# Normalizing and transposing x in a hybrid decoder step: scaling rows on VectorE instead of multiplying by diagonal matrices on TensorE

## The edit

VectorE scales the rows of each tile into one of two row buffers. TensorE transposes them against the identity, one instruction for a block, with no diagonal. VectorE copies the lower four blocks of a tile to `xnT` as before, in one instruction; ScalarE copies the upper four, in one instruction for each block, with the gain as the scale. In ScalarE's order the copies of tile j-1 stand behind the square and the root of tile j. The states are transposed after tile 3 instead of after tile 4. The banks' waits are split into one semaphore for each copying engine.

```diff
-        diag = row_buf[0][:, 0:J * P].rearrange("p (j t) -> p j t", j=J)
+        s_xnU = sem("s_xnU")
 # ScalarE
+            def upper_half(j):
+                r = rows[j]
+                act.wait_ge(s_tx, 2 * j + 2)
+                act.wait_ge(s_small, 1)
+                for m in range(HALF):
+                    last = act.activation(out=xnT[:, HALF + m, j * P:j * P + r], in_=ps[:, 2 * (j % 2) + 1, m * P:m * P + r],
+                                          func=ACT.Copy, scale=gmixT[:, HALF + m:HALF + m + 1])
+                last.then_inc(s_xnU, 1)
...
+                if j:
+                    upper_half(j - 1)
+            upper_half(J - 1)
 # VectorE
             def scale_of(j):
+                r = rows[j]
                 dve.wait_ge(s_ss, 2 * j + 3)
                 link(dve.reciprocal(ss[:, 2, j:j + 1], ss[:, 1, j:j + 1]))
-                dve.tensor_scalar(diag[:, j, :], ident[:], ss[:, 2, j:j + 1], None, ALU.mult).then_inc(s_xr, 1)
+                if j >= 2:
+                    dve.wait_ge(s_tx, 2 * j - 2)
+                dve.tensor_scalar(row_buf[j % 2][0:r, :], h[0:r, j, :], ss[0:r, 2, j:j + 1], None, ALU.mult).then_inc(s_xr, 1)
...
-                for half in range(2):
-                    ks = slice(HALF * half, HALF * half + HALF)
-                    dve.wait_ge(s_tx, 2 * j + half + 1)
-                    dve.tensor_tensor(xnT[:, ks, j * P:j * P + r],
-                                      ps[:, 2 * (j % 2) + half, :].rearrange("p (k t) -> p k t", k=HALF)[:, :, 0:r],
-                                      gmixT[:, ks].unsqueeze(2).to_broadcast([P, HALF, r]), ALU.mult).then_inc(s_xnT, 1)
+                dve.wait_ge(s_tx, 2 * j + 1)
+                dve.tensor_tensor(xnT[:, 0:HALF, j * P:j * P + r], ps[:, 2 * (j % 2), :].rearrange("p (k t) -> p k t", k=HALF)[:, :, 0:r],
+                                  gmixT[:, 0:HALF].unsqueeze(2).to_broadcast([P, HALF, r]), ALU.mult).then_inc(s_xnT, 1)
 # TensorE
+            def states():
+                pe.wait_ge(s_state, 16 * 4)
+                pe.wait_ge(s_small, 1)
+                for c in range(G):
+                    pe.transpose(ps[:, 6, 32 + c * TAPS:32 + (c + 1) * TAPS], cw_rows[:, c * P:(c + 1) * P], ident[0:TAPS, 0:TAPS])
...
             for j in range(J):
                 r = rows[j]
                 pe.wait_ge(s_xr, j + 1)
                 for half in range(2):
                     if j >= 2:
-                        pe.wait_ge(s_xnT, 2 * j - 3 + half)
+                        pe.wait_ge((s_xnT, s_xnU)[half], j - 1)
                     for m in range(HALF):
                         k = HALF * half + m
-                        last = pe.matmul(ps[:, 2 * (j % 2) + half, m * P:m * P + r], lhsT=h[0:r, j, k * P:(k + 1) * P], rhs=diag[0:r, j, 0:r],
-                                         start=True, stop=True)
+                        last = pe.transpose(ps[:, 2 * (j % 2) + half, m * P:m * P + r], row_buf[j % 2][0:r, k * P:(k + 1) * P], ident[0:r, 0:r])
                     last.then_inc(s_tx, 1)
+                if j == J - 2:
+                    states()
 # the states' transposes behind this loop are gone
-            pe.wait_ge(s_xnT, 2 * J)
+            pe.wait_ge(s_xnT, J)
+            pe.wait_ge(s_xnU, J)
```

More of the change, by code:

```diff
@@ L1109, in turn @@
                     last.then_inc(done, 1)
+            def states():
[3 more added lines that the diff above has]
+                    pe.transpose(ps[:, 6, 32 + c * TAPS:32 + (c + 1) * TAPS], cw_rows[:, c * P:(c + 1) * P], ident[0:TAPS, 0:TAPS])
+                    n = NB * PB
+                    pe.transpose(ps[:, 4, c * n:(c + 1) * n], sp_rows[:, c * P:(c + 1) * P], ident[0:n, 0:n])
+                    n = NB // 2 * CB
+                    for a in range(2):
+                        last = pe.transpose(ps[:, 5 + 2 * a, c * n:(c + 1) * n], sc_rows[:, a, c * P:(c + 1) * P], ident[0:n, 0:n])
+                last.then_inc(s_tsmall, 1)
             for j in range(J):
```

## What the kernel has to compute

```python
def rmsnorm(x, g):
    xf = x.astype(jnp.float32)
    y = xf * lax.rsqrt(jnp.mean(xf * xf, axis=-1, keepdims=True) + RMS_EPS)
    return (y * g.astype(jnp.float32)).astype(x.dtype)

def trunk(x, ...):
    xn = rmsnorm(x, g_mix[l])
    proj = xn @ w_in[l]
    y_pool, nb_pool = pool_mix(proj[..., :POOL_CH], pool_buf[l], ...)
    y_conv, nb_conv = conv_mix(proj[..., POOL_CH:], conv_buf[l], ...)
    h = x + jnp.concatenate([y_pool, y_conv], axis=-1) @ w_out[l]
    x = h + moe(rmsnorm(h, g_moe[l]), ...)      # top 4 of 32 experts
    return rmsnorm(x, g_final), new_pool, new_conv
```

## Baseline

| | before |
|---|---|
| device time, median of 3 (lowest to highest) | 1437.86 us (1437.61 to 1438.53) |
| device time of the profiled execution | 1438.18 us |
| its span in the profile | 1435.6 us |
| TensorE busy (matmul) | 1375.2 us, 96% |
| VectorE busy | 1252.4 us, 87% |
| ScalarE busy | 917.2 us, 64% |
| chain that ended last, TensorE's share | 88% |

### Profiler output for the unedited kernel

The page is one execution under the profiler, slowest core; times in us unless marked ns, Lnnn a source line. Parts: engine busy times, 40 slices in busy tenths (PEclk is TensorE's granted clock), DMA queues, the critical chain, the costliest instruction groups (busy, mean ns, idle before and its releaser), DMA issues.

```text
span 1435.6 us, 18418 instructions
## 1 busy us (share of the span) xinstructions
PE 1375.2 (96%) x6236; PEld 1102.8 (77%) x6236; DVE 1252.4 (87%) x987; ACT 917.2 (64%) x655; POOL 237.5 (17%) x154
## 2 busy tenths in 40 slices
PE   7998996999999999999999999999999999999974
PEld 6774455878888888888888888888888888888861
DVE  3879667989999999999999999999999999999957
ACT  2102353777777777777777777777777777777742
POOL 1325000101111111111111111111111111111100
PEclk9999997999999999999999999999999999999997
DMA  9402116899999999999999999999999999999918
GB/s 299 123 30 95 26 48 252 349 369 351 368 367 378 368 367 366 374 366 370 372 364 363 368 375 367 362 366 369 369 365 362 367 377 360 371 364 369 363 59 320
DMA packets 100783, 452.73 MB, mean 315 GB/s; under 512 B 13114, under 2 KB 25946, under 8 KB 66763
## 3 DMA queue, kind: packets, MB, share of 16 engines
q1 hardware_dynamic: 89056, 426.37, 76.2%
q0 software_dynamic: 9776, 19.70, 3.7%
q10 hardware_dynamic: 1931, 6.40, 1.3%
HBM read 446.30 MB, written 22.33 MB: 326 GB/s over the span
## 4 chain that ended last, share of the span: by engine, by line
PE 88%; DVE 5%; issue 3%; DMA 1%; POOL 1%; ACT 1%; DVEq 0%; ACTq 0%; SPq 0%; POOLq 0%
PE ps L1326 70%; PE ps L1146 4%; PE ps L1175 4%; DVE w_lo L827 2%; PE ps L1319 2%; PE ps L1311 2%; PE ps L1338 2%; PE ps L1363 1%; DVE ps L778 1%; PE ps L1120 1%; PE ps L1241 1%; DMA ring<-choice_rows_dram 1%; DVE h L1083 1%; PE ps L1406 0%; DVE h L1072 0%
## 5 line engine op out<-in xcount | busy, mean ns | idle before, releaser
L827 DVE TENSOR_TENSOR w_lo<-ring,w_hi 128x2048 fp32r<-128x2048 f32 x192 | 435.4, 2289 | 43.3 <-ACT w_hi L564 42.0
L827 DVE TENSOR_TENSOR w_lo<-ring_more,w_hi 128x2048 fp32r<-128x2048 f32 x192 | 435.4, 2289 | 41.0 <-ACT w_hi L564 39.5
L564 ACT ACTIVATE w_hi<-ring_more 128x2048 fp32r<-128x2048 f32 x192 | 364.6, 1916 | 113.6 <-PE ps L1326 113.6
L564 ACT ACTIVATE w_hi<-ring 128x2048 fp32r<-128x2048 f32 x192 | 364.8, 1916 | 105.6 <-PE ps L1326 105.5
L1326 PE MATMUL ps<-w_hi,x_hi 128*128 128x512 f32 x992 | 265.3, 389 | 0.0
L1326 PE MATMUL ps<-w_hi,x_lo 128*128 128x512 f32 x992 | 265.2, 389 | 0.0
L1326 PE MATMUL ps<-w_lo,x_hi 128*128 128x512 f32 x992 | 265.1, 389 | 0.0
L436 POOL DMA_INDIRECT choice_rows_dram<-y_sb,row_cur x32 | 89.8, 2806 | 931.1 <-issue 869.0
L1326 PEld LDWEIGHTS ps<-w_lo,x_hi 128*128 128x128 f32 x992 | 186.2, 188 | 38.7
L1326 PEld LDWEIGHTS ps<-w_hi,x_lo 128*128 128x128 f32 x992 | 186.2, 188 | 38.7
L1326 PEld LDWEIGHTS ps<-w_hi,x_hi 128*128 128x128 f32 x992 | 186.0, 188 | 38.8 <-DVE w_lo L827 0.2
(11 more groups left out here) (229 smaller groups left out, 995.3 us busy)
## 6 DMA issues: line engine op xcount, KB each, us to landing
ring<-in_w_gate_up_dram SPq DMA_DIRECT2D x128, 1024.0 KB, 8.1
ring_more<-in_w_gate_up_dram SPq DMA_DIRECT2D x128, 1024.0 KB, 7.9
ring<-in_w_down_dram SPq DMA_DIRECT2D x64, 1024.0 KB, 6.4
ring_more<-in_w_down_dram SPq DMA_DIRECT2D x64, 1024.0 KB, 6.1
ring<-in_w_in_dram SPq DMA_DIRECT2D x12, 512.0 KB, 8.0
wout<-in_w_out_dram SPq DMA_DIRECT2D x1, 4096.0 KB, 14.8
ring<-choice_rows_dram SPq DMA_DIRECT2D x4, 1024.0 KB, 12.8
ring_more<-choice_rows_dram SPq DMA_DIRECT2D x4, 1024.0 KB, 15.4
```

Of the source, the lines that this page charges most:

```text
L564: act.activation(out=w_hi[:, c0 % PARTS, :], in_=raw(c0), func=ACT.Copy).then_inc(s_hi, 1)
L827: dve.tensor_tensor(w_lo[:, c0 % PARTS, :], raw(c0), w_hi[:, c0 % PARTS, :].bitcast(F32), ALU.subtract).then_inc(s_lo, 1)
```

## Expected

The prediction took ScalarE's in-order queue to bound the start of the projection: some 0.6 us later, plus 1.5 us for a slow TensorE pace, together about +2.1 us. That gave 1440.0 us, range 1437.0 to 1443.0.

## Measured

About level: a run takes 0.27% more time than it did.

| | before | after |
|---|---|---|
| device time, median of 20 (lowest to highest) | 1438.2 us (1436.1 to 1439.95) | 1442.39 us (1437.35 to 1444.29) |
| ratio, 95% interval | | 1.0027 (1.0021 to 1.0034) |
| device time of the profiled execution, its span | 1438.18, 1435.6 us | 1444.23, 1442.3 us |
| mean granted TensorE clock of that execution | 0.983 | 0.978 |
| instructions of TensorE | 6236 | 6196 |

The change made the kernel slower by 4.2 us, 0.27%, although TensorE executes 40 instructions fewer. The times of after lie in two groups: 17 executions took 1441.5 to 1444.3 us, and three took 1437.35 to 1437.76 us; in those three the mean granted clock was 0.983, as before, and in the others 0.977 to 0.978, but for one at 0.982.

What follows compares the result with a forecast made beforehand.

Steps and rivals of the forecast that it cites:

- The limit moves from TensorE to ScalarE's queue: Turns of x: halving TensorE's 80 instructions would free about 6 us, but ScalarE's squares, roots and copies would become the limit.
- ScalarE's period: ScalarE's square, square root and four scaled copies for each tile: about 2.5 us a tile.
- The four copies: ScalarE's four 128-column copies with a scale, for each tile: about 1.1 us.
- The price of the queue alone: Start of the projection, delayed by ScalarE's queue: near 24 us, some 0.6 us later than before.
- VectorE's scaling: Scaling ahead of the turns, grown from 128 to 1024 elements: 0.287 us becomes about 1.2 us.
- the clock's term: Gaps between tiles may keep TensorE at its slow pace through the states and into the projection: 1.5 us added.
- strongest other side: TensorE slow for all turns and some 5 us of the projection: about 1442.5 us; slower by over 0.2% had chance 0.33.
- That the start of the projection moves the end: TensorE's projection runs 62 us without a gap, so whatever moves its start moves the end by the same amount.
- That no gain above 0.2% was to be had: Such a gain needs the projection to start before 20.6 us, which ScalarE's queue forbids; chance of faster 0.07.

## Looking back

### Why the prediction had the direction right and the size too small

I forecast 1440.0 us, 2.1 us more than before, in a range from 1437.0 to 1443.0 that took in a lost clock; measured were 1442.39 us, 4.2 us more. The time lies in the range, but the outcome that I gave the largest chance, within 0.2%, did not come; the 0.33 for slower did.

**The cause.** A turn is here the eight transposes of one tile of x on TensorE. In the changed kernel ScalarE squares tile j only after it has copied tile j-2, and those copies wait for TensorE's turn. TensorE therefore idles 1.9 and 1.3 us before tiles 2 and 3, its granted clock falls from 1.00 to 0.50 (2.4 to 1.2 GHz) near 18.2 us, and it comes back only near 31.8 us, in the projection. With only that idle time filled by transposes that nobody reads, the kernel took 1437.63 us against 1437.45 of before on the same chip (ratio 0.9988 to 1.0006), and the clock held at 1.00. Each figure taken against before on its own chip, the fall of the clock costs 4.2 - 0.2 = 4.0 us, give or take some 1.5 us by the two intervals: the loss, as far as the times can tell.

The profiles of the changed and the filled kernel show where it is paid. Tile 3 is turned in 1.97 instead of 1.09 us. The states (the transposes of the cached states and taps) take 4.1 us from the first transpose to tile 4 instead of 2.5. From there the projection comes 2.2 instead of 1.8 us later, and its first four chunks take 64.8 instead of 62.3 us. That is 0.9 + 1.6 + 0.4 + 2.5 = 5.4 us at the fallen clock. A load of small vectors, ahead of the first scaling, came 0.6 us later besides, so the four chunks end 6.0 us later; the two spans differ by 5.3 us. These two executions lie further apart than the medians.

The Trainium skill, "TensorE: Matmul & The Clock Gate", section "HAM oscillation — how this bites in real kernels", tells of a kernel whose bursts of matmuls are parted by waits for a DMA and start each time at the half clock. This trace agrees that waits between bursts can cost the clock, 0.50 from 20 to 30 us; here they were for ScalarE and VectorE, at 1.9 and 1.3 us shorter than the 3 to 5 us that the section draws for its DMA, and the clock fell once.

**The limit moves from TensorE to ScalarE's queue: right.** Halving TensorE's instructions would have freed some 6 us if TensorE had stayed the limit; even with the clock held, the projection started only 0.2 us earlier than before. ScalarE's period was predicted as 2.5 us a tile; its copies start at 12.67, 15.08 and 17.47 us, 2.4 us apart. The four copies were put at 1.1 us and took 1.1.

**The price of the queue alone: somewhat too high, its sign open.** I had the projection start 0.6 us later than before at an unchanged clock. With the idle time filled, and so the clock held, it started 0.2 us earlier in the traces, at 23.35 against 23.51 us, although the load of small vectors came 0.9 us later there. The time was that of before within its interval, -1.7 to +0.9 us.

**VectorE's scaling: mis-sized, on the path.** I took 1.2 us for 1024 elements, in proportion to the 0.287 us for 128 beyond a fixed part; it took 0.754 us. The Trainium skill, "VectorE: DVE Perf Modes", section "The perf-mode tier table (the rule you actually need)", gives `tensor_scalar` on float32 in SBUF twice the rate of `tensor_tensor`. The traces agree: additions of two 1024-element tensors took 1.2 us here. A scaling stands twice in the chain of waits ahead of the projection, before the first turn and before tile 3's, so the error made the forecast start some 0.9 us too late, while the clock's term below was too small: the two misses partly cancel in the forecast time, and that is luck.

**The clock's term: the step that failed.** I added 1.5 us for a slow pace that "may" last into the projection, as a mean of a kept and a lost clock. Measured were 4.0 us. The strongest other side that I had named, slow through all the turns and for some 5 us of the projection, gave 1442.5 us, and the median is 1442.39. Its 5 us came true: the projection runs from 26.8 to 31.8 us at the half clock and loses 2.5 us there. Its path did not quite: TensorE did not stay slow, but turned tile 2 at the fast pace, in 1.10 us, and only then fell back, so part of the agreement is luck. By time and mean clock 3 of 20 executions, at 1437.35 to 1437.76 us, kept the clock: 13.6 us at half of it take 0.005 from the mean, which is 0.983 in those three and 0.978 in most others. The pace of the first tiles in the kernel before gave the price of a slow stretch ahead: 11 instructions in 2 us against 21. I had it in hand and gave the likelier branch too little weight.

**That the start of the projection moves the end: right within 1.4 us.** In the profiles of the changed kernel and of the five kernels tried besides, the span differed from that of before by the shift of the end of the first four chunks, to within 1.4 us.

**That no gain above 0.2% was to be had: the reason holds only for this order.** I said that ScalarE's queue forbids a projection start before 20.6 us. As the change was written it does. With ScalarE's five squares put in front of its copies, and nothing else changed, the projection started at 19.94 us and the median was 1435.91 us against 1437.42 of before, not clear of the noise (0.9978 to 1.0005); two of its eleven executions took over 1441 us. With the copies given back to VectorE it started at 19.64 us, and the kernel took 1434.94 us, 0.17% less than before (0.9974 to 0.9992). Neither median reached 0.2%. Held against the filled kernel, which keeps the clock too, ScalarE's copies hide 1437.63 - 1434.94 = 2.7 us, and their order alone, each kernel taken against before on its chip, 0.2 + 1.5 = 1.7 us. So the change has a gain in it, which ScalarE's queue first hides and then, through the clock, turns into a loss.

**What was ruled out, and what stays open.** The transposes of the states ahead of the last tile are not the cause: with them behind it, as before the change, the clock fell as well and the kernel took 1441.13 us against 1437.45 of before. Nor is it the halved work of TensorE alone: with VectorE copying, the work is as short and the clock holds. Nor does the clock fall because transposes took the place of products: the work that held it in the filled kernel was transposes too. ScalarE's copies in the kernel before, with TensorE's work not halved, cost 1441.37 - 1437.42 = 3.95 us; in the trace of that kernel some 1.8 us are the later start of the projection at an unchanged clock, and 1.5 us come from about 3.4 us at the half clock. What tells a pattern of gaps that loses the clock from one that keeps it stays open: that kernel's gaps up to the states were no longer than 0.8 us, and its clock fell near 24.2 us, when TensorE had been busy without a gap since 21.06 us; the kernel with VectorE's copies had a gap of 0.95 us and kept its clock.

### What to carry to other kernels

When a change takes work from an engine whose clock depends on being busy, price two branches, clock kept and clock lost, and take the lost one's price from the stretch of the trace that already runs at the half pace; a mean of both is a time that none of the 20 executions showed. In an in-order queue, put what feeds the other engines (here the squares and roots of all tiles) ahead of what waits for them (the copies): the same instructions in another order moved the projection's start from 26.82 to 19.94 us, of which 1.2 us are a load of small vectors that came earlier. To test a suspected clock, fill the idle time with work that nobody reads and see whether the time comes back.

### What the runs showed that I had not expected

In the changed kernel TensorE's granted clock fell after gaps of less than 2 us, and came back only after the projection had run for about 5 us without a break. In the first stretch the clock's column reads 1.00 while TensorE completes 11 instructions in 2 us, the slow pace: the first turn takes 1.98 us under a reading of 1.00, tile 3's turn 1.97 us under 0.50, and tile 2's 1.10 us. So the column is no guide ahead of its first change; the count of instructions is.

The small vectors' load, for which the first scaling waits, ends its wait at 7.64 us in the profile before, at 9.11 us in the profile after, and between 7.50 and 8.52 us in the other runs, with the same loads issued ahead of it. That scatter of 1.6 us passes into the start of the turns, and is a part of why the profiles of two kernels differ by more than their medians.
